# Residual encoder layer on eight cores: the first feed-forward's own-token down projection as three split products, eight modulation blocks computed on VectorE in later stages

## The chip, the cores and the metric

One Trainium2 chip, all eight NeuronCores. The 1024 tokens are cut into eight runs of 128 own tokens, one run for each core; every core runs the same program on its own tokens and reads all the weights from HBM for itself. No core waits for another. The metric is the device time of the slowest core in microseconds (us). A profiled execution has a span, from the first to the last instruction of the core that it shows; the span is a little shorter than the time.

## What is computed

One layer with three sublayers, each a norm, a modulation, a function, a second norm and a gated residual:

```python
mod = (silu(c) @ ada_w + ada_b).reshape(9, 1024)      # shift, scale, gate of 3 sublayers
def sublayer(x, i, fn):
    shift, scale, gate = mod[3*i], mod[3*i + 1], mod[3*i + 2]
    h = rms_norm(x, norm_pre[i]) * (1 + scale) + shift
    return x + RES_WEIGHTS[i] * gate * rms_norm(fn(h), norm_post[i])
x = sublayer(x, 0, swiglu(ffn1))      # (silu(h @ w_gate) * (h @ w_up)) @ w_down, 1024 -> 2816 -> 1024
x = sublayer(x, 1, token_mixer)       # w_in, depthwise conv (31 taps) and windowed attention, w_out
x = sublayer(x, 2, swiglu(ffn2))
```

All data is float32. The mixer looks 64 tokens back, so each core also carries 64 halo tokens through the first sublayer and the mixer's input.

## The kernel before

**Weights.** They arrive in blocks of 1 MB (`BLK`, 128 x 2048 float32), 113 of them, in one order that the list `STREAM` writes out by hand. They land in a ring of eight slots, `raw` (`RAW = 8`). SyncE's queue (L394 to L409) issues block n into slot n mod 8, after a wait for the release of block n - 8, strictly in order: a block whose slot is not free holds up all blocks behind it. A block is free once its last reader is done with it (`used`, L342, or a split's low part, or a modulation product).

**Products.** A float32 product on TensorE (PE) is done in one of two ways. Plain float32: `mm(out, x, w)`. Split: ScalarE (ACT) rounds a weight block to `w_hi` (`split_hi`, L453), VectorE (DVE) takes the rest, `w_lo` (`split_lo`, L764), into five slots (`WS`), the activations are split likewise, and PE sums hi x hi, hi x lo and lo x hi, each in one fp32r matmul.

**Stages.** A head (norm, first modulations), then `ffn1`: 22 units of 128 hidden features. In unit f PE does `gate_up(f)` (16 split steps), for odd f `halo_rows(f - 3)` (halo down projection, two units at once), then `own_rows(f - 2)`, the own tokens' down projection (L1385). Both down projections are plain float32 from `raw`. ACT and DVE do the activation (`gB`, `gs`, `th`, `sg`, `us`, `act1`) in between, the splits of the next `gu` block, and DVE also 16 modulation blocks of `ADA1`. Then the mixer: `w_in` tiles on PE, 93 conv taps on DVE in two dependent chains (`conv_taps`), attention, the layer norm of the conv, `w_out` (`out_rows`), `residual(1)`, `third_input()`. Then `ffn2`: 11 units of 256 hidden features, all products split: two `g2` blocks and one `dn1` block a unit, `act_rows` (transposes of the last unit's activation, wait on `a2_r`) and `down2(f - 1)`.

**Modulation.** A block of `ada` gives 256 of the 9 x 1024 modulation values. It is computed either on DVE (`ada`, L775: two products with `silu_c` of 128 x 1024 with an accumulated sum) or on PE (`group_mm`, 16 narrow matmuls, then a copy by ACT in `group_rows` and `group_cols`). `ROW_MODS` lists what PE does, `GROUPS` in which groups.

## Time and profile before

| what | before |
|---|---|
| time, median of 2 runs | 411.74 us (409.81 to 413.68) |
| the profiled execution's own time | 409.81 us |
| its span, slowest core (core 7) | 407.9 us |
| spans of the eight cores | 403.3 to 407.9 us |
| busy PE, weight load, DVE, ACT | 369.4, 285.5, 285.3, 193.8 us |
| DMA | 120.35 MB, 295 GB/s over the span |

PE is the TensorE matmul, PEld its weight load, which runs beside it. Matmul ends are modelled, so a busy PE is not PE at its peak; the distance between the starts of matmuls in a row says what one costs. The chain of waits follows the work back from the last instruction, at each step to what released it. In a timeline, a bracket behind an instruction gives the idle time of its engine just before it and what ended it.

### The profile page before, as it was taken

What the parts mean: (1) busy time and instruction counts of PE and PEld (TensorE: products, weight loads), DVE (VectorE), ACT (ScalarE), POOL (GpSimd) and SP (SyncE); (2) the same over time, 40 slices, a digit from 0 to 9 for tenths busy, and PEclk for the clock granted to TensorE, in tenths of its full rate; (3) what the DMA queues carried; (4) which work ended last, traced back from release to release, by engine and by line L of the source; (5) the groups of instructions that cost most, each with busy time, mean ns of one, the idle gap of its engine ahead of it and who ended that gap; (6) DMA issues with size and microseconds to landing.
All of it is one profiled execution on the core that took longest, in us unless ns stands there. A gap on an engine that the chain in (4) does not pass through costs nothing.

```text
span 407.9 us, 6520 instructions; the slowest of 8 cores (403.3 to 407.9 us)
## 1 busy us (share of the span) xinstructions
PE 369.4 (91%) x2060; PEld 285.5 (70%) x2060; DVE 285.3 (70%) x538; ACT 193.8 (48%) x303; POOL 13.1 (3%) x32
## 2 busy tenths in 40 slices
PE   3724999999999999999996999999899999899993
PEld 1413897787687686787646999954567877687872
DVE  2456673977678769769256879976427799979873
ACT  5333662433333433420368542374538666667741
POOL 2000000000000000000000802000000000000000
PEclk9955599999999999999996999999889999999998
DMA  7999999959999999999999558919999999999501
GB/s 200 317 350 345 337 337 340 333 172 314 336 347 343 351 342 340 347 322 321 349 348 334 185 206 267 344 48 314 334 340 339 349 349 347 341 349 310 200 0 51
DMA packets 17026, 120.35 MB, mean 295 GB/s; under 512 B 1889, under 2 KB 2017, under 8 KB 2530
## 3 DMA queue, kind: packets, MB, share of 16 engines
q1 hardware_dynamic: 16994, 119.95, 86.9%
q8 instruction: 17, 0.28, 0.3%
q14 instruction: 15, 0.12, 0.1%
HBM read 119.42 MB, written 0.52 MB: 294 GB/s over the span
## 4 chain that ended last, share of the span: by engine, by line
PE 78%; DVE 9%; issue 4%; DMA 4%; ACT 3%; SPq 1%; DVEq 0%; ACTq 0%
PE pgu L1339 18%; PE py L1392 10%; PE pgu L1337 7%; PE pgu L1511 5%; PE ph L1404 5%; PE pgu L1467 5%; PE pgu L1468 4%; PE pgu L1472 4%; DMA raw<-ada 4%; PE py L1542 3%; PE py L1369 2%; PE py L1371 2%; PE py L1370 2%; PE ph L1268 1%; PE ph L1262 1%
## 5 line engine op out<-in xcount | busy, mean ns | idle before, releaser
L767 DVE TENSOR_TENSOR w_lo<-raw,w_hi 128x2048 fp32r<-128x2048 f32 x53 | 120.3, 2285 | 13.0 <-ACT w_hi L461 13.0
L1339 PE MATMUL pgu<-h,w_hi 128*128 128x384 f32 x352 | 114.7, 391 | 8.1 <-DVE w_lo L773 8.1
L461 ACT ACTIVATE w_hi<-raw 128x2048 fp32r<-128x2048 f32 (+1 forms) x57 | 104.0, 1849 | 6.1 <-DMA raw<-gu 5.0
L1337 PE MATMUL pgu<-h,w_lo 128*128 128x192 f32 x308 | 80.1, 260 | 0.0
L1339 PEld LDWEIGHTS pgu<-h,w_hi 128*128 128x128 f32 x352 | 66.9, 195 | 12.7 <-issue 12.7
L782 DVE SCALAR_TENSOR_TENSOR raw<-raw,silu_c 128x1024 f32<-128x1024 f32 x40 | 48.5, 1220 | 22.6 <-DMA raw<-ada 22.6
L1337 PEld LDWEIGHTS pgu<-h,w_lo 128*128 128x128 f32 x308 | 60.9, 198 | 0.0
L1392 PE MATMUL py<-raw,hf_buf 128*128 128x512 f32 x88 | 42.4, 606 | 0.1
L1511 PE MATMUL pgu<-work,raw 128*128 128x192 f32 (+1 forms) x224 | 34.9, 319 | 1.7 <-ACT work L540 1.7
L1511 PEld LDWEIGHTS pgu<-work,raw 128*128 128x128 f32 x224 | 34.6, 196 | 1.9 <-issue 1.9
L1467 PE MATMUL pgu<-w_hi,h 128*128 128x512 f32 x88 | 35.8, 407 | 0.0
L1468 PE MATMUL pgu<-w_lo,h 128*128 128x512 f32 x88 | 34.4, 391 | 0.0
L1392 PEld LDWEIGHTS py<-raw,hf_buf 128*128 128x128 f32 x88 | 15.6, 189 | 20.2 <-issue 20.2
L568 ACT ACTIVATE th<-gs 128x192 f32<-128x192 f32 x22 | 8.0, 364 | 45.4 <-DVE gs L918 45.4
L1472 PE MATMUL pgu<-w_hi,h 128*128 128x512 f32 x88 | 27.1, 390 | 0.0
L564 ACT ACTIVATE gB<-pgu 128x192 f32<-128x192 f32 x22 | 7.2, 329 | 35.2 <-PE pgu L1339 35.0
L1404 PE MATMUL ph<-raw,hf_buf 128*64 128x512 f32 x88 | 21.3, 605 | 0.0
L1467 PEld LDWEIGHTS pgu<-w_hi,h 128*128 128x128 f32 x88 | 16.5, 188 | 3.9 <-issue 0.8
L1472 PEld LDWEIGHTS pgu<-w_hi,h 128*128 128x128 f32 x88 | 16.5, 188 | 3.7
L1468 PEld LDWEIGHTS pgu<-w_lo,h 128*128 128x128 f32 x88 | 16.6, 188 | 3.0
L1369 PE MATMUL py<-w_hi,act 128*128 128x512 f32 x44 | 17.4, 395 | 0.1
L1371 PE MATMUL py<-w_hi,act 128*128 128x512 f32 x44 | 17.1, 389 | 0.0
(216 smaller groups left out, 441.8 us busy)
## 6 DMA issues: line engine op xcount, KB each, us to landing
raw<-ada SPq DMA_DIRECT2D x36, 1024.0 KB, 14.2
raw<-gu SPq DMA_DIRECT2D x22, 1024.0 KB, 14.8
raw<-dn SPq DMA_DIRECT2D x22, 1024.0 KB, 15.4
raw<-g SPq DMA_DIRECT2D x22, 1024.0 KB, 14.4
raw<-w_in SPq DMA_DIRECT2D x7, 1024.0 KB, 10.7
raw<-w_out SPq DMA_DIRECT2D x4, 1024.0 KB, 10.8
x_own_sb<-x_own SPq DMA_DIRECT2D x1, 512.0 KB, 4.9
y<-x_own_sb SPq DMA_DIRECT2D x2, 256.0 KB, 2.1
```

Source lines behind the costliest of these rows:

```text
L461: act_fn(split_of(b)[0][:, first:end], src[:, first:end], ACT.Copy).then_inc(hi_r, 1)
L767: TTo(lo, raw_at(b)[0], hi.bitcast(F32), ALU.subtract).then_inc(lo_r, 1)
L782: STT(half, half, 1.0, silu_c[:, :], ALU.mult, ALU.mult, accum_out=modacc[:, m, j:j + 1]).then_inc(ada_used, 1)
L1337: mm(to, wlo[:, w], h_hi, start=False, stop=False)
L1339: last = mm(at, whi[:, w], h_k, start=k == 0, stop=k == KT - 1)
L1369: mm(py[:, d], a_hi, hi[:, d], start=first and i == 0, stop=False)
L1392: last = mm(py[:, d], act1(f)[:, HALO:T], w[:, d], start=f == 0, stop=f == NF - 1)
L1404: last = mm(ph[n * HALO:(n + 1) * HALO, 0:512], act1(f + i)[:, 0:HALO], w[:, n * 512:(n + 1) * 512], start=f + i == 0, stop=f + i == NF - 1)
L1467: mm(bank(f % 2), hv[:, k, 0:OWN], hi[:, i, :], start=k == 0, stop=False)
L1468: mm(bank(f % 2), hv[:, k, 0:OWN], lo[:, i, :], start=False, stop=False)
L1472: last = mm(bank(f % 2), hv[:, k, OWN:2 * OWN], hi[:, i, :], start=False, stop=k == KT - 1)
L1511: last = mm(bank(ti % 4)[:, at], w[:, k * P:(k + 1) * P], h2[:, k, at], start=k == 0, stop=k == KT - 1)
```

## The change

In `ffn1` the weights of the own-token down projection are split too: 11 more blocks go through `split_hi` and `split_lo`, the activation of each unit is split by a copy on ACT (`act1_hi`) and a subtraction on DVE (`act1_lo`), and `own_rows` does three fp32r products for each half instead of one float32 product. `halo_rows` stays in float32. The `dn0` blocks stand one unit earlier in `STREAM`. Four of the 16 modulation blocks leave `ffn1` (the list `LATE`) and are computed by DVE just before `residual(1)`; the four blocks of modulation 8 go from PE (group 2, which is gone) to DVE, one in each of the first four units of `ffn2`. The split of block `g2 (1, 1)` moves on DVE from behind the attention into the conv taps, that of `dn1 (0)` from ahead of `residual(1)` into the first unit of `ffn2`. A `keep_busy` of three float32 matmuls, whose result nobody reads, stands where two blocks of group 2 were. Some scratch buffers change their homes (not shown in full).

```diff
-ROW_MODS = {0: (0, 1, 2, 3), 5: (0, 1, 2, 3), 6: (2, 3), 7: (2, 3), 8: (0, 1, 2, 3)}
+ROW_MODS = {0: (0, 1, 2, 3), 5: (0, 1, 2, 3), 6: (2, 3), 7: (2, 3)}
 PAIR = 2 * P
...
-def unit_steps(f):
-
-    todo = unit_blocks(0, f)
-    early = todo[:1] if f == 0 else []
-    return early, todo[len(early):]
-
-
 def unit_down(f):
 
-    if f == NF - 1:
-        return [("dn", 0, NF // 2 - 1)]
-    return [("dn", 0, f // 2 - 1)] if f % 2 == 0 and f else []
+    return [("dn", 0, f // 2)] if f % 2 else []
...
 GATE2 = 6
-ADA1_AT = 4
 ADA2 = ada_blocks(6, 7)
 ADA0 = ada_blocks(0, 1)
-ADA1 = [[]] * ADA1_AT + spread(ada_blocks(2, 3, 4) + ADA2[0:2] + ADA2[4:6], NF - 1 - ADA1_AT) + [[]]
-GATE1, GATE_2 = ada_blocks(5), ada_blocks(8)
+ADA1_UNITS = (2, 4, 6, 8, 10, 12, 14, 15, 16, 18, NF - 2, NF - 1)
+ADA1 = [[b for b, u in zip(ada_blocks(2, 3, 4), ADA1_UNITS) if u == f] for f in range(NF)]
+LATE = ADA2[0:2] + ADA2[4:6]
+GATE1 = ada_blocks(5)
+ADA8 = [[b] for b in ada_blocks(8)] + [[]] * (NU - ADA)
...
-GROUPS = [GATE1, ADA2[2:4] + ADA2[6:8], GATE_2]
+GROUPS = [GATE1, ADA2[2:4] + ADA2[6:8]]
 MIX = [*GROUPS[0], ("in", 0), ("in", 1), ("in", 2), ("in", 3), ("g2", 0, 0), ("g2", 0, 1), ("in", 4), ("g2", 1, 0), ("in", 5),
-       ("g2", 1, 1), ("in", 6), ("out", 2), ("out", 3), ("out", 0), ("out", 1), ("dn", 1, 0), *GROUPS[1], *GROUPS[2]]
+       ("g2", 1, 1), ("in", 6), GROUPS[1][0], *LATE[:3], ("out", 2), ("out", 3), ("out", 0), ("out", 1), *GROUPS[1][1:], LATE[3], ("dn", 1, 0)]
 
 STREAM = [ADA0[n] for n in (0, 4, 1, 5, 2, 6)] + [("gu", 0), ADA0[7], ADA0[3], ("gu", 1)]
 for unit in range(NF):
     STREAM += unit_down(unit) + unit_blocks(0, unit) + ADA1[unit]
 STREAM += MIX
 for unit in range(NU):
-    STREAM += [b for b in unit_blocks(1, unit) if b not in MIX]
+    STREAM += ADA8[unit] + [b for b in unit_blocks(1, unit) if b not in MIX]
 AT = {b: n for n, b in enumerate(STREAM)}
-WEIGHTS = [b for b in STREAM if b[0] not in ("ada", "in", "out") and b[:2] != ("dn", 0)]
+WEIGHTS = [b for b in STREAM if b[0] not in ("ada", "in", "out")]
 WN = {b: n for n, b in enumerate(WEIGHTS)}
...
 EARLY = ("g2", 1, 0)
-AHEAD = (EARLY, ("g2", 1, 1), ("dn", 1, 0))
+AHEAD = (EARLY, ("g2", 1, 1))
...
         cacc = sb("cacc", [P, CT, OWN])
+        mod_rows = ((cacc[:, :, :].rearrange("p c t -> p (c t)"), hf_buf[:, 0:D // 2]),
+                    (x_halo[:, 0:D // 2], x_halo[:, D // 2:D]))
 
         q_buf = hf_buf[:, 0:512].rearrange("p (c g t) -> p c g t", c=2, g=4)
         v_tok = hf_buf[:, 512:768].rearrange("p (c d) -> p c d", c=2)
         k_buf, v_buf = gB, uB
-        ln_r, ln_var = sb("ln_r", [P, OWN]), sb("ln_var", [P, OWN])
+        ln_r, ln_var = th[:, 0:OWN], sg[:, 0:OWN]
         dist = sb("dist", [P, 2, P])
...
                 a.wait_ge(row_mm, PE_ADAS.index(GROUPS[0][2 * half + 1]) + 1)
-                a.wait_ge(ada_used, 2 * len(DVE_ADAS))
-                at = slice(half * 512, (half + 1) * 512)
-                act_fn(mod_rows[:, at], (ph[:, 512:1024], bank(3))[half], ACT.Copy).then_inc(grp_r, 1)
+                act_fn(mod_rows[0][half], (ph[:, 512:1024], bank(3))[half], ACT.Copy).then_inc(grp_r, 1)
 
             def group_rows(g):
 
                 a.wait_ge(row_mm, PE_ADAS.index(GROUPS[g][-1]) + 1)
-                a.wait_ge(col_mm, ADA + g)
-                width = PAIR * len(GROUPS[g])
-                act_fn(mod_rows[:, 0:width], (None, pgu, ph)[g][:, 0:width], ACT.Copy).then_inc(grp_r, 1)
+                act_fn(x_halo[:, :], pgu[:, 0:PAIR * len(GROUPS[g])], ACT.Copy).then_inc(grp_r, 1)
...
+            def act1_hi(f):
+
+                a.wait_ge(a_r, f + 1)
+                act_fn(act1_split(f)[0], act1(f)[:, HALO:T], ACT.Copy).then_inc(act1_hi_r, 1)
+
             def ffn1():
                 for f in range(NF):
-                    todo = unit_steps(f)
                     G, up = bank(2 * (f % 2)), bank(2 * (f % 2) + 1)
-                    for b in todo[0] if f == 0 else []:
+                    if f == 0:
+                        split_hi(("gu", 2))
+                    for b in unit_down(f):
                         split_hi(b)
+                    if f:
+                        act1_hi(f - 1)
                     a.wait_ge(gate_mm, f + 1)
...
                     act_fn(th[:, 0:T], gs[:, :], ACT.Tanh, scale=0.5).then_inc(th_r, 1)
-                    for b in todo[0] if f else []:
-                        split_hi(b)
                     a.wait_ge(up_mm, f + 1)
                     if f:
                         a.wait_ge(u_sum, f)
                     act_fn(uB[:, :], up[:, T:2 * T], ACT.Copy).then_inc(uB_r, 1)
-                    for b in todo[1]:
-                        split_hi(b)
+                    if f + 3 < NF:
+                        split_hi(("gu", f + 3))
+                act1_hi(NF - 1)
                 load_table(ACT.Sqrt)
...
             load_table(ACT.Sqrt)
-            split_hi(("dn", 1, 0))
             post_norm(1)
...
+            def act1_lo(f):
+
+                dve.wait_ge(act1_hi_r, f + 1)
+                hi, lo = act1_split(f)
+                TTo(lo, act1(f)[:, HALO:T], hi.bitcast(F32), ALU.subtract).then_inc(act1_lo_r, 1)
+
             def ffn1():
-                late = []
                 for f in range(NF):
-                    todo = unit_steps(f)
                     G, up = bank(2 * (f % 2)), bank(2 * (f % 2) + 1)
-
+                    halves = [(b, r) for b in ADA1[f] for r in range(2)] if f < NF - 1 else []
+                    if f + 2 < NF:
+                        split_lo(("gu", f + 2))
                     dve.wait_ge(gB_r, f + 1)
                     TTo(gs[:, :], G[:, 0:T], gB[:, :], ALU.add).then_inc(g_sum, 1)
-                    for b in late + (todo[0] if f == 0 else []):
+                    if f:
+                        act1_lo(f - 1)
+                    for b in unit_down(f):
                         split_lo(b)
-                    late = todo[1]
-                    halves = [(b, r) for b in ADA1[f] for r in range(2)] if f < NF - 2 else []
-                    for b, r in halves[:-1]:
+                    for b, r in halves:
                         ada(b, r)
-                    if f == NF - 4:
+                    if f == NF - 2:
                         gate_diag(0)
...
                     STT(act1(f), us[:, :], 0.5, sg[:, 0:T], ALU.mult, ALU.mult).then_inc(a_r, 1)
-                    for b, r in halves[-1:]:
-                        ada(b, r)
+                act1_lo(NF - 1)
...
                             act2_lo(f - 1)
-                    if f == 2:
-                        modulation(8, 0, KT, 2)
+                    adas(ADA8[f])
                     if f == GATE2 - 1:
...
             ffn1()
-            adas(ADA1[NF - 2])
+            adas(ADA1[NF - 1])
             halo_gate()
...
             glu(3)
+            conv_taps(8)
+            split_lo(("g2", 1, 1))
             conv_taps(TAPS * CT)
...
             weights(1)
-            split_lo(("g2", 1, 1))
             dve.wait_ge(lroot_r, 1)
...
             nc.vector.tensor_copy(gate_b[:, :], pgu[:, 1024:2048]).then_inc(gb_r, 1)
-            split_lo(("dn", 1, 0))
+            adas(LATE)
             residual(1)
...
+            def keep_busy(dst, count):
+
+                for _ in range(count):
+                    mm(dst[:, 0:2 * P], ident[:, :], dist[:, :, :].rearrange("p c k -> p (c k)"), start=True, stop=True)
+
             def halo_total(n):
...
-                w = dn_half(f)
-                pe.wait_ge(a_r, f + 1)
+                b = ("dn", 0, f // 2)
+                wait_split(pe, b)
+                pe.wait_ge(act1_lo_r, f + 1)
+                (hi, lo), (w_h, w_l) = act1_split(f), halves(b)[f % 2]
                 for n in range(2):
                     d = slice(n * 512, (n + 1) * 512)
-                    last = mm(py[:, d], act1(f)[:, HALO:T], w[:, d], start=f == 0, stop=f == NF - 1)
+                    mm(py[:, d], hi, w_h[:, d], start=f == 0, stop=False)
+                    mm(py[:, d], hi, w_l[:, d], start=False, stop=False)
+                    last = mm(py[:, d], lo, w_h[:, d], start=False, stop=f == NF - 1)
                     if f == NF - 1:
...
                         down2(f - 1)
-                    else:
-                        group_mm(2, range(3, 4))
-                    if f == 1:
-                        group_down(2)
                     if f == GATE2:
...
             group_down(1)
-            group_mm(2, range(0, 2))
+            keep_busy(ph, 3)
             pe.wait_ge(gb_r, 2)
             transposes(2)
-            pe.wait_ge(mods_r, mods_at(7))
-            group_mm(2, range(2, 3))
             ffn2()
```

Three places of the new order, as the compiled programs have it.

VectorE from the end of the mixer to the first unit of `ffn2`, before. L1182 copies the mixer's gate, L973 begins `residual(1)`, L902 ends the input of `ffn2`, L959 and L963 are the activation of unit 0:

```order
L1182 COPY gate_b<-pgu 128x1024
L767 TENSOR_TENSOR w_lo<-raw,w_hi 128x2048
L973 TENSOR_SCALAR mean<-half_ssq 128x1
...
L902 TENSOR_TENSOR h<-hf_buf,h 128x2x128 x4
L959 SCALAR_TENSOR_TENSOR sg<-th,pgu 128x256
L963 SCALAR_TENSOR_TENSOR a_f<-sg,pgu 128x256
```

The same place now:

```order
L1187 COPY gate_b<-pgu 128x1024
L782 SCALAR_TENSOR_TENSOR raw,modacc<-raw,silu_c 128x1024 x4
L809 SCALAR_TENSOR_TENSOR modcol<-modacc,cols_sb 128x4
L782 SCALAR_TENSOR_TENSOR raw,modacc<-raw,silu_c 128x1024 x4
L809 SCALAR_TENSOR_TENSOR modcol<-modacc,cols_sb 128x4
L813 SCALAR_TENSOR_TENSOR amul<-modcol,cols_sb 128x4
L977 TENSOR_SCALAR mean<-half_ssq 128x1
...
L902 TENSOR_TENSOR h<-hf_buf,h 128x2x128 x4
L767 TENSOR_TENSOR w_lo<-raw,w_hi 128x2048
L782 SCALAR_TENSOR_TENSOR raw,modacc<-raw,silu_c 128x1024 x2
L963 SCALAR_TENSOR_TENSOR sg<-th,pgu 128x256
L967 SCALAR_TENSOR_TENSOR a_f<-sg,pgu 128x256
```

The eight products of `LATE` now stand ahead of `residual(1)` in place of one split, and a split and two products ahead of the first activation of `ffn2`.

SyncE's queue from the mixer's last `w_in` block on, before (the eight `ada` rows are groups 1 and 2):

```order
L409 DMA raw<-w_in 128x2048
L409 DMA raw<-w_out 128x2048 x4
L409 DMA raw<-dn 128x2048
L409 DMA raw<-ada 128x2048 x8
L409 DMA raw<-g 128x2048 x2
```

The same now:

```order
L409 DMA raw<-w_in 128x2048
L409 DMA raw<-ada 128x2048 x4
L409 DMA raw<-w_out 128x2048 x4
L409 DMA raw<-ada 128x2048 x4
L409 DMA raw<-dn 128x2048
L409 DMA raw<-ada 128x2048 x2
L409 DMA raw<-g 128x2048 x2
```

By `STREAM`, the first four `ada` blocks here are group 1's first and three of `LATE`. The second four are the other three of group 1 and the last of `LATE`; with eight slots they go into the slots of the first four, in that order.

VectorE in the conv, behind the last gated tile (L1109, now L1113), before:

```order
L1109 SCALAR_TENSOR_TENSOR x_halo_sb<-sg,pgu 128x192
L1110 TENSOR_SCALAR x_halo_sb<-x_halo_sb,cols_sb 128x64
L1096 TENSOR_SCALAR cacc<-x_halo_sb,cols_sb 128x128
L1096 TENSOR_SCALAR x_halo_sb<-x_halo_sb,cols_sb 128x128
L1099 SCALAR_TENSOR_TENSOR cacc<-x_halo_sb,cols_sb,cacc 128x128
```

And now, eight taps later:

```order
L1103 SCALAR_TENSOR_TENSOR x_halo_sb<-x_halo_sb,cols_sb 128x128
L767 TENSOR_TENSOR w_lo<-raw,w_hi 128x2048
L1103 SCALAR_TENSOR_TENSOR cacc<-x_halo_sb,cols_sb,cacc 128x128
```

The split of `g2 (1, 1)` now stands among the taps; before, it stood behind the softmax's division (L1142).

## Rows read from the trace of the kernel before

**Rows 1.** The page's first line.
```profile
span 407.9 us, 6520 instructions; the slowest of 8 cores (403.3 to 407.9 us)
```

**Rows 2.** Busy time by stretch, with granted PE clock, DMA share and rate.
```profile
49.00:207.00 158.00, 157.93 (x854) 119.91 (x854) 110.94 (x188) 59.17 (x90) 0.00 (x0) 1.00 0.97 327
287.00:300.00 13.00, 11.65 (x121) 7.44 (x120) 6.11 (x20) 6.11 (x12) 0.00 (x0) 0.74 0.99 338
```

**Rows 3.** Chain of waits, first feed-forward: first and last of ten like pieces.
```profile
58.69 1.72 PE py L1392 x4
...
191.26 1.72 PE py L1392 x4
```

**Rows 4.** Timeline of PE and its weight loads, a split down projection of ffn2.
```profile
377.65 0.19 PEld L1369 LDWEIGHTS py<-w_hi,act 128*128 128x128 f32 x1
377.88 0.39 PE L1369 MATMUL py<-w_hi,act 128*128 128x512 f32 x1
...
380.60 0.39 PE L1467 MATMUL pgu<-w_hi,h 128*128 128x512 f32 x1
```

**Rows 5.** Timeline of DVE in a unit of ffn1.
```profile
110.41 2.28 DVE L767 TENSOR_TENSOR w_lo<-raw,w_hi 128x2048 fp32r<-128x2048 f32 x1
112.61 1.22 DVE L782 SCALAR_TENSOR_TENSOR raw<-raw,silu_c 128x1024 f32<-128x1024 f32 x1
113.75 0.35 DVE L928 SCALAR_TENSOR_TENSOR sg<-th,gs 128x192 f32<-128x192 f32 x1
```

**Rows 6.** Chain of waits at the end of the conv taps.
```profile
260.84 0.36 DVE cacc L1099
...
261.50 0.88 DVE work L1125 x2
```

**Rows 7.** Timeline of DVE, end of the mixer.
```profile
269.37 2.28 DVE L767 TENSOR_TENSOR w_lo<-raw,w_hi 128x2048 fp32r<-128x2048 f32 x1
273.29 0.29 DVE L1165 TENSOR_SCALAR ln_var<-ph 128x128 f32<-128x128 f32 x1 [1.63 <-ACT x_halo_sb L741]
...
279.08 1.22 DVE L1182 COPY gate_b<-pgu 128x1024 f32<-128x1024 f32 x1
...
287.10 0.15 DVE L973 TENSOR_SCALAR mean<-half_ssq 128x1 f32<-128x1 f32 x1 [3.03 <-ACT work L621]
...
293.53 0.75 DVE L873 TENSOR_SCALAR work<-x_own_sb,r_x 128x1024 f32<-128x1024 f32 x1
```

**Rows 8.** DMA issues of 225 to 262 us: count, size, us to landing.
```profile
raw<-g SPq DMA_DIRECT2D x1, 1024.0 KB, 5.9
```

**Rows 9.** Instructions on raw, 255 to 300 us: their DMAs' landing.
```profile
DMA to landing us min/median/max: 6.9/11.7/21.3
```

**Rows 10.** Chain of waits into ffn2 (L1208 transposes, L1467 first product).
```profile
297.39 1.79 PE pgu L1208 x8
299.18 1.00 PE ph L1262 x16
300.18 0.43 PE pgu L1467
```

**Rows 11.** Timeline of DVE in ffn2.
```profile
302.87 0.43 DVE L902 TENSOR_TENSOR h<-hf_buf,h 128x256 fp32r<-128x256 f32 x1 [0.78 <-ACT h L535]
...
306.97 0.42 DVE L963 SCALAR_TENSOR_TENSOR a_f<-sg,pgu 128x256 f32<-128x256 f32 x1
...
336.60 0.42 DVE L963 SCALAR_TENSOR_TENSOR a_f<-sg,pgu 128x256 f32<-128x256 f32 x1 [0.17 <-DVE sg L959]
...
340.13 4.49 DVE L767 TENSOR_TENSOR w_lo<-raw,w_hi 128x2048 fp32r<-128x2048 f32 x2 [0.58 <-ACT w_hi L461]
...
345.13 0.42 DVE L963 SCALAR_TENSOR_TENSOR a_f<-sg,pgu 128x256 f32<-128x256 f32 x1 [0.17 <-DVE sg L959]
...
355.22 0.42 DVE L963 SCALAR_TENSOR_TENSOR a_f<-sg,pgu 128x256 f32<-128x256 f32 x1 [0.17 <-DVE sg L959]
```

**Rows 12.** Stretches in which PE has gaps, and the end of the DMA.
```profile
265.00:270.00 5.00, 4.01 (x26) 3.00 (x25) 4.37 (x21) 3.71 (x17) 0.00 (x0) 1.00 0.10 39
290.00:295.00 5.00, 3.85 (x28) 3.21 (x32) 2.51 (x9) 3.88 (x6) 0.00 (x0) 0.71 0.99 331
355.00:360.00 5.00, 4.10 (x19) 3.47 (x20) 4.34 (x5) 3.54 (x3) 0.00 (x0) 1.00 1.00 349
380.00:385.00 5.00, 5.00 (x24) 3.96 (x23) 4.83 (x5) 2.54 (x3) 0.00 (x0) 1.00 0.55 210
```

## What the change does to the time: the prediction

> **What bounds the kernel now.** I read the busy time by stretch first, then the chain of waits, then the timelines of the engines at the places where the chain changes hands. The profiled execution has a span of 407.9 us [rows 1] and a time of 409.81 us; the median of the two runs is 411.74 us. The sum below is made against 409.81.
>
> In the first feed-forward PE is busy for 157.93 of 158 us at the full clock, while DVE has 110.94 us of work and the DMA share is 0.97 [rows 2]. The chain runs through PE alone there: two units take (191.26 - 58.69) / 9 = 14.73 us [rows 3]. So PE sets the pace, with DMA just behind it. In the conv taps the chain is on DVE until 261.50 us, when the attention's scores begin [rows 6]. From the mixer's end on it passes from `residual(1)` on DVE (287.10) over the normed input (293.53 to 294.28) [rows 7] to PE's transposes at 297.39 and the first product of the second feed-forward at 300.18 [rows 10]. PE comes 3.1 us later than DVE there, since it does modulation blocks first. In that feed-forward a unit takes PE and DVE nearly the same: from one activation to the next it is 345.13 - 336.60 = 8.53 us, in which DVE is idle for 0.58 us only [rows 11].
>
> **The down projection in ffn1.** Today one unit's `own_rows` takes 1.72 us [rows 3]. The split form is to be seen in the second feed-forward: twelve matmuls of 512 columns take 380.60 - 377.88 = 2.72 us, or 0.227 us each [rows 4]. Six of them are 1.36 us, so each unit saves 0.36 us, and 22 units **7.9 us**. This needs the engines that feed it to keep up. The average unit then takes 14.73 / 2 - 0.36 = 7.0 us. DVE has, for each unit, one `gu` split of 2.2 us (112.61 - 110.41), and either a `dn` split of 2.2 us or a modulation block of 2 x 1.14 = 2.3 us (113.75 - 112.61 for one half) [rows 5], and five small operations of about 0.3 us with their gaps, together some 6.2 us. That fits, with 0.8 us to spare. DMA brings four blocks in two units instead of nearly five, and so has slack where today it has none. The last modulation block, behind the loop, has PE's last down projections beside it. I take the whole 7.9 us; if DVE did stall PE in some units, it would be half of that.
>
> **The split in the conv.** `split_lo` of `g2 (1, 1)` moves from 269.37, where DVE afterwards still idles 1.63 us until ACT's root comes [rows 7], into the taps, where DVE is the chain [rows 6]. There nothing hides it: **+2.2 us**. At its old place it had cost nothing, so nothing comes back.
>
> **The LATE blocks.** I keep the clock of before and add the shift of 7.9 - 2.2 = 5.7 us at the end. DVE is done with the gate's copy at 280.3 [rows 7]. Three blocks of 2.3 us end at 282.5, 284.8 and 287.1. But the ring has eight slots. By that order the third block of group 1 waits for the slot of the first LATE block, the fourth for that of the second, and the fourth LATE block for that of the third. They are issued at 282.6, 284.9 and 287.2. A lone block lands 5.9 us after its issue [rows 8], 6.9 at the least in the stretch next to it [rows 9]; I take 6.1, so 288.7. Behind it each needs 1.05 MB at 338 GB/s [rows 2], 3.1 us: 291.8 and 294.9. Only then can DVE do the fourth block and its modulation (2.7 us), until 297.6. `residual(1)` is queued behind it on DVE: it begins 10.5 us later than at 287.10, and ACT's root, the second norm and the normed input wait with it. The input is ready at 294.28 + 10.5 = 304.8. From transposes to first product, the two groups of work between them aside, I count 2.1 us (the first pair of transposes, ACT's modulation and its rounding). So the second feed-forward begins at 306.9 instead of 300.18: **+6.7 us**. The 3.1 us that PE had been late, and two modulation blocks less on PE, are in that.
>
> **The start of ffn2.** DVE today ends its input at 303.30 and the first activation at 307.39 [rows 11]. Now, with everything 6.7 us later, it has a `dn1` split, whose high part ACT can only make after its own input (to 311.5, then 2.2 us), and a block of modulation 8 (2.3 us) ahead of it. The activation, 1 us, ends at 317.0. That is 9.6 us later than today: **+2.9 us** beyond the late start. Then three units have a block each on a DVE that has 0.58 us of idle time in 8.53: between 10.2 us (all of it used) and 10.8 (none). I take 10.7, as the idle time is a wait for ACT, which waits for PE's transposes, which wait for DVE. `act_rows` waits for the activation, and with it the rest of the unit on PE. The fourth activation then ends at 317.0 + 32.1 = 349.1, today at 337.02 [rows 11]. Today's three units take 9.9 us on average, since PE has the copy and columns of group 2 in them, so this is **+2.5 us**. From there on nothing is changed: the next unit is 8.5 us in both, and that with the gate's diagonals 10.1 (355.22 - 345.13), on a DVE with no slack in either.
>
> **DMA at the end.** Its bytes are the same, but 33 blocks remain behind the fourth LATE block: 294.9 + 33 x 3.1 = 397.2, less 5.7, so 391.5 us, where today the last lands at about 382.7 [rows 12]. PE by then is at unit 10, which needs its last block at some 404. It is hidden, by more than 5 us.
>
> **Sum.** -7.9 + 2.2 + 6.7 + 2.9 + 2.5 = +6.4 us. The last three terms hang together: each holds only if the one ahead is passed on in full. Against 409.81 this is 416.2, against the median 418.1. I put the prediction between them, at **417.0 us**.
>
> **Rivals.**
>
> A. *The forecast*: 411.5 to 421 us, with its ends where the landing takes 5.9 or 6.9 us, a unit 10.2 or 10.8, and ffn1 gives 7.9 or half.
>
> B. *The LATE wait is shorter or hidden.* If the fourth block landed by 288, `residual(1)` would lose only some 3 us, and the start of the feed-forward nothing, since PE had 3.1 us to spare. The sum is then -7.9 + 2.2 + 0 + 2.9 + 2.5 = about 0: 408 to 411.5. For it: landings of 5.9 us exist [rows 8]. Against it: the block's issue itself waits for the third block's end, 287.1, the moment at which the residual could begin.
>
> C. *Faster by over 2%.* Only the first term comes, and DVE's 9.1 us of modulation 8 in the second feed-forward lies in idle time: 409.81 - 7.9 = 402. This needs DVE to have about 2 us a unit free; above 0.6 us a unit it decides against it, and the row shows 0.58 [rows 11].
>
> D. *The clock.* PE waits about 2 us in each of the first units, and for long ahead of the second feed-forward. The row of 290 to 295, with 3.85 of 5 us busy, shows a granted clock of 0.71, that of 265 to 270 with 4.01 and that of 355 to 360 with 4.10 show 1.00 [rows 12]. [...] If the clock fell to 1.2 GHz in four units, each would take 3 to 4 us more: 422 to 430. The page "TensorE: Matmul & The Clock Gate" of the Trainium skill ("HAM oscillation — how this bites in real kernels") says that a loop whose bursts are separated by waits can fall to the half clock at each wait. The trace agrees in part: the stretch with the longest gap lost the clock, those with short ones did not.
>
> E. *Weight loads.* The split form loads weights six times a unit, plain float32 four. Were a load of 0.19 us [rows 4] not beside the matmul, `own_rows` would take 6 x (0.19 + 0.227) = 2.5 us, 22 x 0.8 = 17 us more: 428 or above. The starts 0.227 us apart leave no room for that. The Trainium skill's "Perfetto Trace Analysis" (Identifying the Most-Contended Engine) says to judge PE by the busy share of weight loads, and not by that of matmuls. By it the change would add work to PE: 2 x 0.19 us a unit, 8 us in all; the spacing in this trace speaks for the columns instead.
>
> **How the numbers follow.** Chances: A 0.56, B 0.15, C 0.08, D 0.18, E 0.03. Of A about a fifth lies beyond 2%, which is about what a measurement of this kernel can tell from no change (419.9 us on the median). So: faster 0.08, within 2% 0.60, slower 0.32. The range for 8 in 10 leaves out C and the upper half of D with E: 407 to 424 us.
>
> **What would show it.** Right: pieces of `own_rows` in the chain of 1.4 us and a first feed-forward of about 150 us; the conv's end 5.7 us earlier than now, not 7.9; DVE waiting for DMA of `ada` for some 7 us ahead of `residual(1)`; the first product of the second feed-forward at 300 to 302; activations 10 to 11 us apart in its first four units. Wrong: `residual(1)` before 285, or activations 8.6 us apart, would make B or C of it; a clock of under 0.9 between 300 and 345 D; starts of L1404 to L1406 over 0.3 us apart E.

## The result and the profile after

| what | after |
|---|---|
| time, median of 13 runs | 428.05 us; beside it the kernel before, 409.74 us |
| ratio | 1.0413 (95% interval 1.0377 to 1.045): slower, by 16.9 us on 409.74 |
| the profiled execution | 427.09 us; span 425.3 us on core 0 (416.3 to 425.3 us) |

The forecast was 417 us, between 407 and 424. Some of the runs below fell on two chips on which most cores stood at a granted clock near 0.81 for most of the second half, and where the kernel before took 446.2 and 428.8 us. On the other chips it took 413 to 415 us. Times are compared only with the kernel before on the same chip.

The changed kernel by stretch (busy us of PE, PEld, DVE, ACT, POOL, then granted clock, DMA share, GB/s; [rows 2, 12] for the kernel before):

```profile
49.00:200.00 151.00, 149.09 (x881) 125.58 (x881) 128.29 (x202) 84.07 (x125) 0.00 (x0) 0.99 0.98 310
263.00:268.00 5.00, 4.73 (x18) 3.86 (x19) 3.04 (x15) 2.77 (x11) 0.00 (x0) 0.50 0.46 192
295.00:300.00 5.00, 1.06 (x6) 1.09 (x6) 4.38 (x14) 1.21 (x2) 0.00 (x0) 0.50 0.98 333
325.00:330.00 5.00, 2.95 (x15) 2.18 (x14) 4.83 (x8) 0.91 (x2) 0.00 (x0) 1.00 0.02 5
355.00:360.00 5.00, 5.00 (x18) 3.96 (x17) 4.43 (x4) 4.69 (x4) 0.00 (x0) 0.72 1.02 344
```

PE has gaps ahead of the stretches from 263 and 295 us and a half clock in them; and from 325 to 330 us, with blocks still to come, nothing moves on DMA. The chain of waits in `ffn1`, a start for each product of `own_rows` (against [rows 3]):

```profile
67.08 0.43 PE py L1404
...
73.29 0.23 PE py L1404
73.52 0.24 PE py L1405
73.76 0.23 PE py L1406
...
192.34 0.43 PE py L1404
```

Six products take 1.4 us, and two units (192.34 - 67.08) / 9 = 13.92 us instead of 14.73. The chain at the mixer's end (against [rows 7, 10]):

```profile
277.76 1.22 DVE gate_b L1187
278.98 4.59 DVE raw L782 x8
...
283.76 2.39 DVE raw L782 x4
286.22 8.11 DMA raw<-ada
...
294.42 2.39 DVE raw L782 x4
...
297.34 0.17 DVE mean L977
...
298.94 3.54 PE ph L1278 x16
302.48 2.77 PE ph L1245 x6
...
307.35 0.47 PE pgu L1481
```

(In this view `raw L782` counts two entries for each product, the product and the reading of its sum: x4 is one block.) The fourth LATE block is on its way for 8.11 us, and `residual(1)` begins 19.6 us behind the copy of `gate_b`, before 8.0. Behind it PE's group columns (L1278) and `keep_busy` (L1245) run at half clock, and the transposes start when `keep_busy` is done, at 305.25, 0.9 us behind the normed input on DVE (to 304.32). What `keep_busy` costs was not tried by itself. Last, three timelines in `ffn2`: SP's queue, ACT's splits and DVE's activations.

```profile
296.87 18.16 SPq L409 DMA_DIRECT2D raw<-g  x2
316.99 0.33 SPq L409 DMA_DIRECT2D raw<-dn  x1
327.58 0.33 SPq L409 DMA_DIRECT2D raw<-ada  x1
328.00 0.86 SPq L409 DMA_DIRECT2D raw<-g  x2
```

```profile
338.06 1.91 ACT L461 ACTIVATE w_hi<-raw 128x2048 fp32r<-128x2048 f32 x1 [4.71 <-DMA raw<-g]
...
350.18 1.91 ACT L461 ACTIVATE w_hi<-raw 128x2048 fp32r<-128x2048 f32 x1 [3.25 <-DMA raw<-g]
```

```profile
328.02 0.42 DVE L967 SCALAR_TENSOR_TENSOR a_f<-sg,pgu 128x256 f32<-128x256 f32 x1 [0.17 <-DVE sg L963]
...
338.67 0.42 DVE L967 SCALAR_TENSOR_TENSOR a_f<-sg,pgu 128x256 f32<-128x256 f32 x1 [0.17 <-DVE sg L963]
...
352.43 0.42 DVE L967 SCALAR_TENSOR_TENSOR a_f<-sg,pgu 128x256 f32<-128x256 f32 x1 [0.17 <-DVE sg L963]
```

SP issues the last block of modulation 8 at 327.58, when DVE has used the second one (to 327.5); the `g` block queued right behind it is ready for ACT only at 338.06. The `g` blocks behind the third one are issued at 338.24, when DVE has used it, and the first of them is ready at 350.18. Units 1 and 2 take 10.65 us, unit 3 takes 13.76; on the eight cores of this execution unit 3 takes 11.4 to 14.0 us. Set against the kernel before, point by point along the chain (core 0 against core 7):

| stretch | before | after | difference, running sum |
|---|---|---|---|
| to the end of `ffn1` | 208.56 | 200.51 | -8.05 |
| to `glu(3)` | 35.1 | 37.8 | +2.75, -5.3 |
| to the first scores (`alibi`) | 17.9 | 20.0 | +2.2, -3.1 |
| to the copy of `gate_b` | 17.6 | 19.4 | +1.8, -1.3 |
| to `residual(1)` | 8.0 | 19.6 | +11.6, +10.2 |
| to the first product of `ffn2` | 13.1 | 10.0 | -3.1, +7.2 |
| to its first activation | 7.2 | 10.4 | +3.2, +10.4 |
| three units | 29.6 | 35.1 | +5.4, +15.8 |
| two more units | 18.6 | 20.1 | +1.5, +17.3 |
| to the end | 52.3 | 52.3 | 0 |

The two cores are those with the latest end, and they differ from the others in the first two rows. In the kernel before `residual(0)` begins at 208.58 us on core 7 and at 205.10 to 206.42 on the other seven; in the changed kernel it begins at 198.72 to 201.18. From the middle of the eight cores to the middle `ffn1` gains 5.1 us (205.6 to 200.5), and the way from there to `glu(3)` loses about 1.0 us instead of 2.75.

### The profile page after: what moved, and what is told of

Same layout as the page of the kernel before. It is cut to its first block, busy times and chain, and to the rows that moved or that the text cites. A ratio compares the mean times of both kernels' runs of the same rounds, so it can differ in the third digit from the quotient of the medians.

```text
span 425.3 us, 6611 instructions; the slowest of 8 cores (416.3 to 425.3 us)
## 1 busy us (share of the span) xinstructions
PE 362.6 (85%) x2030; PEld 295.2 (69%) x2030; DVE 322.6 (76%) x587; ACT 217.6 (51%) x335; POOL 13.8 (3%) x32
## 4 chain that ended last, share of the span: by engine, by line
PE 48%; DMA 23%; DVE 14%; issue 8%; ACT 5%; SPq 1%; DVEq 0%; ACTq 0%
PE pgu L1349 14%; DMA raw<-dn 7%; DMA raw<-gu 6%; PE pgu L1347 6%; DMA raw<-ada 5%; DMA raw<-g 5%; PE ph L1418 5%; DVE raw L782 4%; DVE w_lo L767 3%; PE py L1404 3%; ACT w_hi L461 3%; PE py L1405 2%; PE py L1406 2%; PE pgu L1481 2%; PE pgu L1482 2%
## 5 line engine op out<-in xcount | busy, mean ns | idle before, releaser
L767 DVE TENSOR_TENSOR w_lo<-raw,w_hi 128x2048 fp32r<-128x2048 f32 x64 | 145.7, 2287 | 19.3 <-ACT w_hi L461 19.1
L461 ACT ACTIVATE w_hi<-raw 128x2048 fp32r<-128x2048 f32 (+1 forms) x68 | 125.2, 1859 | 31.3 <-DMA raw<-g 16.4
L1349 PE MATMUL pgu<-h,w_hi 128*128 128x384 f32 x352 | 103.8, 361 | 8.1 <-DVE w_lo L773 8.1
L1349 PEld LDWEIGHTS pgu<-h,w_hi 128*128 128x128 f32 x352 | 65.6, 191 | 9.0 <-issue 8.1
L782 DVE SCALAR_TENSOR_TENSOR raw<-raw,silu_c 128x1024 f32<-128x1024 f32 x48 | 56.8, 1222 | 18.6 <-DMA raw<-ada 18.6
L1347 PEld LDWEIGHTS pgu<-h,w_lo 128*128 128x128 f32 x308 | 59.6, 193 | 1.0 <-issue 1.0
L1481 PE MATMUL pgu<-w_hi,h 128*128 128x512 f32 x88 | 36.4, 414 | 0.5 <-ACT h L531 0.5
L1521 PEld LDWEIGHTS pgu<-work,raw 128*128 128x128 f32 x224 | 35.1, 199 | 1.9 <-issue 1.9
L1486 PE MATMUL pgu<-w_hi,h 128*128 128x512 f32 x88 | 28.7, 409 | 0.0
L1404 PE MATMUL py<-w_hi,act 128*128 128x512 f32 x44 | 19.0, 431 | 1.9 <-DVE w_lo L767 1.9
L554 ACT ACTIVATE act<-hf_buf 128x128 fp32r<-128x128 f32 x22 | 6.7, 303 | 21.7 <-DVE hf_buf L941 21.7
L1406 PE MATMUL py<-w_hi,act 128*128 128x512 f32 x44 | 17.7, 403 | 0.0
L1379 PE MATMUL py<-w_hi,act 128*128 128x512 f32 x44 | 17.6, 400 | 0.1
L1405 PE MATMUL py<-w_lo,act 128*128 128x512 f32 x44 | 17.7, 403 | 0.0
## 6 DMA issues: line engine op xcount, KB each, us to landing
raw<-w_out SPq DMA_DIRECT2D x4, 1024.0 KB, 14.7
```

Source lines behind the costliest of these rows:

```text
L461: act_fn(split_of(b)[0][:, first:end], src[:, first:end], ACT.Copy).then_inc(hi_r, 1)
L767: TTo(lo, raw_at(b)[0], hi.bitcast(F32), ALU.subtract).then_inc(lo_r, 1)
L782: STT(half, half, 1.0, silu_c[:, :], ALU.mult, ALU.mult, accum_out=modacc[:, m, j:j + 1]).then_inc(ada_used, 1)
L1347: mm(to, wlo[:, w], h_hi, start=False, stop=False)
L1349: last = mm(at, whi[:, w], h_k, start=k == 0, stop=k == KT - 1)
L1404: mm(py[:, d], hi, w_h[:, d], start=f == 0, stop=False)
```

## Experiments

Numbers of units and stretches are of single cores where a core is named. Ratios are to the kernel before on the same chip, with 95% intervals; a difference to the changed kernel is one of ratios, from different chips unless it is said.

**The changed kernel again, as a control.**

> The changed kernel itself, as the control for the three others of this call, since the kernel before took 429 us on one chip and 446 us on another where it took 410 us when this change was timed: the granted clock stood at 0.81 for most of ffn2 on cores there. If the clock only stretches what TensorE does, the stalls of the changed kernel cover part of it: ratio to the kernel before 1.03 to 1.045 on a chip like the first, 1.01 to 1.03 on one with cores at 0.81.

Measured: 1.0384 (1.0309 to 1.0459). In the profiled execution its cores end between 416.2 and 428.1 us, and differ in unit 3 most: 11.4 us on core 0, 12.7 on core 1, 14.2 on core 2.

**Undo the split alone.** `own_rows` in float32, no split of the `dn0` blocks nor of the activation, 12 blocks in `ffn1` (shortened):

```diff
-                    mm(py[:, d], hi, w_h[:, d], start=f == 0, stop=False)
-                    mm(py[:, d], hi, w_l[:, d], start=False, stop=False)
-                    last = mm(py[:, d], lo, w_h[:, d], start=False, stop=f == NF - 1)
+                    last = mm(py[:, d], act1(f)[:, HALO:T], w[:, d], start=f == 0, stop=f == NF - 1)
```

> Undoes the split alone: own_rows() of ffn1 in fp32 again, no split of the down blocks and of the activation, all else as in the changed kernel, so 12 blocks of modulation in ffn1. Theory F (as I forecast: TensorE bounds ffn1, and 1.4 us instead of 1.72 us a unit for the own rows are the gain): a pair of units goes from 13.4 to 14.1 us or more, ffn1 ends 7 to 8 us later, time 5 to 8 us above the changed kernel. Theory G (the gain came from the four blocks that left ffn1, since ffn1 was held by transfers; e6 with the split and 16 blocks had pairs of 13.9 to 14.2 us): the pair stays within 0.2 us of 13.5 and the time within 2 us.

**The split alone**: the kernel before with the whole `ffn1` code of the change, but with its 16 modulation blocks there.

```diff
-ADA1 = [[]] * ADA1_AT + spread(ada_blocks(2, 3, 4) + ADA2[0:2] + ADA2[4:6], NF - 1 - ADA1_AT) + [[]]
+ADA1_UNITS = (2, 4, 5, 6, 8, 9, 10, 12, 13, 14, 16, 17, 18, 19, NF - 2, NF - 1)
+ADA1 = [[b for b, u in zip(ada_blocks(2, 3, 4) + ADA2[0:2] + ADA2[4:6], ADA1_UNITS) if u == f] for f in range(NF)]
```

> From the kernel before: only the first part of the change, the own-token down projection of ffn1 in three split products, with all 16 blocks in ffn1 and modulation 8 on TensorE as before. Theory F (TensorE bounds ffn1 and the split saves 0.8 us a pair): a pair at 13.9 to 14.2 us, time 5 to 8 us below the kernel before, ratio 0.980 to 0.988. Rival B (transfers bound ffn1 once TensorE is quicker, 14.7 to 15.1 us a pair): ratio 0.998 to 1.010.

Measured: 1.0507 (1.0444 to 1.057) for the first, 4 to 5 us above the changed kernel on the same chip, and 1.0079 (1.0063 to 1.0095) for the second, on the chip of 428.8 us: slower than the kernel before, not faster. `ffn1` from 60 to 190 us, in turn the kernel before, the changed kernel, plain rows with 12 blocks, split rows with 16:

```profile
60.00:190.00 130.00, 130.00 (x707) 98.67 (x706) 98.05 (x163) 46.03 (x68) 0.00 (x0) 1.00 1.00 334
```

```profile
60.00:190.00 130.00, 130.00 (x790) 110.68 (x790) 113.76 (x180) 71.77 (x105) 0.00 (x0) 1.00 0.96 313
```

```profile
60.00:190.00 130.00, 130.00 (x711) 99.18 (x710) 88.51 (x137) 48.93 (x73) 0.00 (x0) 1.00 0.92 302
```

```profile
60.00:190.00 130.00, 129.98 (x786) 110.24 (x787) 119.30 (x188) 69.10 (x101) 0.00 (x0) 1.00 0.99 331
```

And the start of `residual(0)` over the eight cores of each, in the same order, with the middle (median) in brackets: 205.1 to 208.6 (205.6), 199.3 to 202.5 (201.1), 206.2 to 209.1 (207.6), 204.6 to 209.8 (207.5). Neither half alone brings it forward; both together do, by 4.5 us here and 5.1 in the profiled execution of the result. With the split alone DMA stays near its rate (331 GB/s on this core), and the chain of waits has a `raw<-ada` transfer of 8.02 us in it. With fewer blocks alone DMA falls to a share of 0.92. Inside the stage the units do get quicker by that: from the third activation to the 21st two units take 14.2 to 14.4 us on the eight cores, in the kernel before 14.7 to 15.0, in the changed one 13.7 to 14.0. So the transfers held PE back in the kernel before too; the rest of the stage takes this gain back, where exactly was not followed. The four LATE blocks had to leave `ffn1` for the split to pay, and what they cost elsewhere is its price. The next run puts them back, with modulation 8 left on DVE in `ffn2`:

```diff
-ADA1 = [[b for b, u in zip(ada_blocks(2, 3, 4), ADA1_UNITS) if u == f] for f in range(NF)]
+ADA1 = [[b for b, u in zip(ada_blocks(2, 3, 4) + ADA2[0:2] + ADA2[4:6], ADA1_UNITS) if u == f] for f in range(NF)]
...
-            adas(LATE)
```

> From the changed kernel: the four late blocks are used in ffn1 again (16 blocks there instead of 12); modulation 8 stays on VectorE in ffn2. Theory L (the late blocks cost 10 to 12 us between the copy of gate_b and residual(1), and ffn1 has room on all engines): a pair of units of ffn1 stays at 13.9 to 14.2 us, residual(1) follows the copy by 8 us, and the time falls by 10 to 12 us, to 417. Rival B (ffn1 is bound by transfers: 16 instead of 12 of its blocks, 4.6 MB a pair at 325 GB/s is 14.8 us): ffn1 gives its 8 us back, 5 us above that, 422 to 425.

Measured: 1.0156 (1.0136 to 1.0176) against the 428.8 us of that chip. Its `ffn1` reached `residual(0)` at 205.8 to 210.6 us, as in the run with the split alone: theory B for `ffn1`. Both theories' times were reckoned for the full clock, and neither can be read here. The changed kernel was not run on that chip, so what the blocks cost at their late place is not read from this time.

**The fourth LATE block behind the residual.**

```diff
-            adas(LATE)
+            adas(LATE[:3])
             residual(1)
             third_input()
+            adas(LATE[3:])
```

> Only the place of the fourth late modulation block changes: its two products come after residual(1) and third_input() instead of ahead of them. Its transfer takes the ring slot of the third late block, so it is issued when the third has been used (286.1 us in the changed kernel) and lands 8.2 us later. Theory R (this landing holds residual(1) and all behind it): residual(1) starts at about 287 us instead of 297.3, the fourth block still lands at about 294, the first product of ffn2 moves from 307.4 to about 300, and the time falls by 6 to 7.5 us, to 421 (1.025 times the kernel before). Rival H (something later is waited for anyway: the split of the first down block, the ring of ffn2): the wait moves behind, the first product gains, but the activations of units 2 and 3 stay where they were; time falls by under 2 us.

> The kernel of e1 once more: only the fourth late block moved behind third_input(). Theory R: residual(1) 8.3 us behind the copy instead of 18 to 20, first product 5 to 7 us earlier, time 5 to 7 us below the changed kernel (ratio to the kernel before 1.022 to 1.027). Rival H (given back in units 1 to 3, where slots are freed no earlier): 3 us or less, ratio 1.032 or more.

Measured: the first fell on the chip of 446.2 us (443.4); the second 1.0268 (1.0211 to 1.0325), 5 to 6 us below the changed kernel (its two intervals are 1.0377 to 1.045 and 1.0309 to 1.0459, and the second overlaps). `residual(1)` follows the copy by 8.3 us (276.33 to 284.62, core 2), a gain of about 10. DVE and, in the second fence, ACT then show why half of it is given back:

```profile
284.62 0.15 DVE L977 TENSOR_SCALAR mean<-half_ssq 128x1 f32<-128x1 f32 x1
...
293.20 0.15 DVE L837 TENSOR_SCALAR var<-ssq 128x1 f32<-128x1 f32 x1 [5.02 <-ACT root L466]
```

```profile
290.65 1.02 ACT L494 ACTIVATE x_halo_sb<-pgu 128x1024 f32<-128x1024 f32 x1 [5.11 <-PE pgu L1273]
```

ACT copies group 1's rows ahead of the norm's squares, and group 1's last block is in the same ring: it waits for the second LATE block's slot. The wait moves from DVE to ACT, but shorter: the time falls as theory R said, and part of the gain is given back as rival H said. Units 2 and 3 take 11.35 and 13.86 us on this core, though here no stretch of 5 us between 285 and 385 us has a DMA share under 0.98. So a stop of the transfers is not all that holds unit 3.

**Modulation 8's products first in each unit**, ahead of the unit's splits on DVE; nothing is added or removed:

```diff
                 for f in range(NU):
+                    adas(ADA8[f])
                     for n, b in enumerate(unit_blocks(1, f)):
...
-                    adas(ADA8[f])
```

> In each of the first four units of ffn2 VectorE makes the two products of modulation 8 ahead of the unit's splits instead of behind them, so that their ring slots come free some 7 us earlier. Theory S (unit 3 starves because the issue of the fourth block of modulation 8, and the g and down blocks queued behind it on SP, wait for the use of the second one at 327.4 us): unit 3 falls from 13.8 to about 10.7 us, the transfer share at 325 to 330 us is no longer 0.02, and the time falls by 3 to 4.5 us, to 424. Rival W (splits that come 2.4 us later make TensorE wait for w_lo instead): units 1 to 3 at 11 us or more each, time the same or 1 to 3 us slower.

> The kernel of e4 once more: modulation 8's products ahead of each unit's splits. Theory S (slot of the second block frees 7 us earlier, so the blocks behind it on SP are issued earlier): unit 3 at 10.7 us instead of 11.4 to 14.9, units 1 and 2 at 10.2, and no fall of the clock behind it; time 3 to 5 us below the changed kernel, ratio to the kernel before 1.027 to 1.032. Rival W (the wait moves to the splits): 1.035 or more.

Measured: first 443.5 beside 446.2 us; then 1.02 (1.012 to 1.028), about 8 us below the changed kernel. The stretch without transfers is gone, and unit 3 takes 10.73 us (core 0; DMA share and rate are the last two numbers):

```profile
325.00:330.00 5.00, 3.53 (x16) 2.63 (x15) 5.00 (x6) 3.95 (x4) 0.00 (x0) 1.00 1.03 347
```

```profile
332.45 0.42 DVE L967 SCALAR_TENSOR_TENSOR a_f<-sg,pgu 128x256 f32<-128x256 f32 x1 [0.17 <-DVE sg L963]
...
343.18 0.42 DVE L967 SCALAR_TENSOR_TENSOR a_f<-sg,pgu 128x256 f32<-128x256 f32 x1 [0.17 <-DVE sg L963]
```

It is 10.7 us on all eight cores, units 1 and 2 are 10.1 to 10.2, and unit 5 is 10.1 to 10.2. The 8 us are twice what I had expected, since it is the late cores, with 12.7 to 14.2 us in unit 3 and 12 in unit 5, that set the time. Theory S holds for unit 3; its time was too small by half.

**DVE's work in `ffn2` made small.**

```diff
-                half = src[:, r * D:(r + 1) * D]
+                width = 16 if m == 8 else D
+                half = src[:, r * D:r * D + width]
```

> Leaves work out: the eight products of modulation 8 run over 16 of their 1024 columns, so the last gate is not the reference's; transfers, waits and slot releases stay. Theory V (VectorE is the bound of the first units: 10.66 us a unit with 0.4 us idle, of which 2.4 us are these products): units 1 and 2 fall to 8.5 to 8.9 us, the first activation comes 2.3 us earlier, and because slots come free earlier unit 3 falls from 13.8 to under 10: time falls by 9 to 12 us, to 417. Rival M (the transfers set the pace): units 1 and 2 stay at 9.9 or more and unit 3 keeps 12 or more, ScalarE waiting for the g blocks; time falls by 3 us or less.

> The kernel of e2_mod8_tiny once more, beside three others on another chip (leaves work out: the eight products of modulation 8 run over 16 of 1024 columns). Theory V (VectorE bounds the first units of ffn2): units 1 and 2 at 8.5 to 8.9 us, unit 3 under 10, time 9 to 12 us below the changed kernel's 428, to 417. Rival M (the transfers set the pace): units 1 and 2 at 9.9 or more, unit 3 at 12 or more, 425 or more.

Measured: 443.6 us beside 446.2, and 0.9983 (0.9971 to 0.9994) of 428.8 us. Both chips held the clock low in this stage, and the 9 to 12 us of theory V can't be read there. The units of the first (core 1) say more:

```profile
315.39 0.42 DVE L968 SCALAR_TENSOR_TENSOR a_f<-sg,pgu 128x256 f32<-128x256 f32 x1
323.99 0.42 DVE L968 SCALAR_TENSOR_TENSOR a_f<-sg,pgu 128x256 f32<-128x256 f32 x1 [0.17 <-DVE sg L964]
```

Unit 1 falls from 10.65 to 8.60 us, by 2.05 of the 2.3 us of the products left out: DVE was its bound (8.6 to 8.7 on the eight cores; 9.6 to 9.9 on the second chip, at a granted clock of 0.81). Theory V ends there: unit 2 took 9.7 us, and unit 3 10.4 on this core and up to 13.4 on others, although nearly all of DVE's added work was gone. What is left there fits the transfers, rival M.

**The conv's split back behind `weights(1)`.**

```diff
-            conv_taps(8)
-            split_lo(("g2", 1, 1))
             conv_taps(TAPS * CT)
...
             weights(1)
+            split_lo(("g2", 1, 1))
```

> Undoes one part: the low half of g2(1,1) is split behind weights(1) again, not inside the convolution taps. Theory P (the 2.29 us lie on VectorE's path to the first scores, and the stretch behind ran at half the granted clock because TensorE had waited longer): the first alibi comes 2.2 us earlier, the granted clock at about 260 to 266 us is 1.00 again, and the time falls by 2.2 to 4 us, to 424 to 426. Rival Q (clock and wait are not tied): 2.2 us at most, clock in that stretch still 0.5. Rival Z (the later landing of the fourth late block swallows it): time the same.

> The kernel of e3 once more: only the split of g2(1,1) back behind weights(1). Theory P (2.2 us on VectorE's path, and 1.2 us more because TensorE's gap ahead of the mean halved its clock): first alibi 1.9 to 2.2 us earlier, from there to the copy of gate_b 17.6 instead of 18.2 to 18.9 us as in c2, time 2 to 3.4 us below the changed kernel. Rival Z (the landing of the fourth late block, issued when the third is used, follows all of it): still 2 to 3.4 us, since that chain starts at the copy; if it started elsewhere, 0.

Measured: 448.9 beside 446.2 us; then 1.0354 (1.0285 to 1.0423), 1 to 2 us below the changed kernel, with intervals that overlap. The traces are clearer. From the first scores to the copy of `gate_b` it is 17.61 to 17.65 us on the eight cores, 18.15 to 19.4 on the sixteen cores of the changed kernel's two traces, 17.6 before the change. Windows of core 0, this kernel and then the changed one, and the latter's timeline of PE in the profiled execution:

```profile
257.00:262.00 5.00, 4.34 (x29) 3.38 (x27) 4.26 (x21) 4.44 (x20) 0.00 (x0) 1.00 0.02 3
```

```profile
257.00:262.00 5.00, 2.38 (x11) 2.42 (x12) 3.26 (x15) 3.74 (x19) 0.00 (x0) 0.71 0.74 254
```

```profile
262.86 2.04 PE L1588 MATMUL ph<-cacc,ones 128*128 128x128 f32 x8 [3.44 <-ACT cacc L724]
```

With the split in the taps PE is done before the conv is, waits 3.4 us, and then goes on at a granted clock of 0.5, that is 1.2 GHz. On the eight cores this wait is 2.15 to 4.85 us, and each shows a granted clock of 0.51 to 0.83 from 260 to 265 us; with the split back behind `weights(1)` each shows 1.00.

**Versions meant to beat both.** First the two moves on DVE shown above, together.

> Two moves on VectorE at once, nothing removed: the fourth late block's products behind third_input(), and modulation 8's products ahead of each unit's splits. Theory R and S together: the first product of ffn2 22 us behind the copy of gate_b instead of 29.5, unit 3 at 10.7 instead of 13.8 us: 7 plus 3 to 4.5 us, so about 417 to 418 (1.02 times the kernel before). Rival H (the wait moves on to the first down block of ffn2, whose transfer stands behind the fourth late block, or to the first g blocks): 421 to 425.

> The kernel of c1 once more beside the changed kernel. Its cores at full clock ended 10.7 to 11.6 us before those of the changed kernel. Theory R and S: 8 to 11 us below the changed kernel of this call. Rival H (waits that only move): 4 us or less below it.

Both moves together: 0.991 (0.9891 to 0.993) of 428.8 us on the one chip, 1.0203 (1.0128 to 1.0278) on another, no better than the 1.02 of modulation 8 first alone, and about 7 us below the changed kernel on the same chip, where 8 to 11 were expected. The two gains do not add. On core 0 the first activation ends 34.93 us behind the copy, 38.36 with modulation 8 first alone, but unit 3 takes 12.17 us again, not 10.73. In both DMA stands at its rate from 285 to 385 us (this kernel, then the other, core 0):

```profile
285.00:385.00 100.00, 83.82 (x383) 65.69 (x376) 78.32 (x101) 57.30 (x57) 0.00 (x0) 0.91 1.00 334
```

```profile
285.00:385.00 100.00, 83.00 (x372) 66.63 (x373) 81.39 (x103) 58.28 (x58) 0.00 (x0) 0.93 1.00 336
```

At 334 GB/s a block takes 3.1 us, so the four blocks that each of the first units brings along take 12.5 us, by estimate, and DVE would be done in 10.2. A unit that starts earlier then waits for its blocks. That fits all three kernels (the fourth block behind, modulation 8 first, both), but no run changes what is loaded here, so it is argued, not shown.

Then modulation 8 on TensorE again, as a third group:

```diff
-            keep_busy(ph, 3)
+            group_mm(2, range(0, 2))
             pe.wait_ge(gb_r, 2)
             transposes(2)
+            pe.wait_ge(mods_r, mods_at(7))
+            group_mm(2, range(2, 3))
```

> A version to beat both: ffn1 as in the changed kernel (split, 12 blocks); the fourth late block behind third_input(); g2(1,1) split behind weights(1); modulation 8 in a TensorE group again as before. Sum from cores at full clock: ffn1 -6 to -8 us, late transfers ahead of the mixer +2.7, three late blocks hidden behind the output rows 0, fourth block +2.4, first down block of ffn2 split later +2, against the kernel before: -1 to -3 us, ratio 0.992 to 0.998. If the first down block's transfer (now behind the fourth late block) holds unit 0: ratio 1.00 to 1.01.

1.0167 (1.0119 to 1.0215), where 0.992 to 1.01 was expected. Units 1 to 5 are as before the change, but the first activation comes 38.8 us behind the copy of `gate_b` (core 0), before the change 26 to 28. PE waits for group 2, whose blocks now stand at the end of the same queue, ahead of its transposes (core 0):

```profile
294.84 1.94 PE L1278 MATMUL ph<-raw,silu_pad 128*32 128x256 f32 x16 [3.85 <-DMA raw<-ada]
298.07 1.93 PE L1278 MATMUL ph<-raw,silu_pad 128*32 128x256 f32 x16 [1.29 <-DMA raw<-ada]
```

From here two orders changed, and then also two blocks less in the mixer:

```diff
-            group_mm(2, range(0, 2))
             pe.wait_ge(gb_r, 2)
             transposes(2)
...
-                        group_mm(2, range(3, 4))
+                        pe.wait_ge(mods_r, mods_at(7))
+                        group_mm(2, range(4))
...
-            group_rows(1)
             pre_norm(2)
+            group_rows(1)
```

> From c2 only the two orders (transposes ahead of group 2, norm squares ahead of group 1's rows); the fourth late block stays in the mixer's ring. If group 2 and group 1 held the norm input: copy of gate_b to first activation falls from 38.8 to 30 to 32 us (the fourth block's landing stays), time 6 to 8 us below c2's, ratio 0.997 to 1.002. Rival (the fourth block's landing held it): 2 us or less below c2's.

> From c2: 14 of the 16 blocks in ffn1, two late ones (both landed by the time VectorE asks), TensorE turns the norm input ahead of group 2 and makes all four blocks of group 2 behind unit 0 of ffn2, ScalarE does the norm's squares ahead of group 1's rows. If the ring was the whole loss: copy of gate_b to first activation 27 to 29 us as in the kernel before, ffn1 within 1.5 us of the changed kernel's, ratio to the kernel before 0.985 to 0.995. Rival (14 blocks already fill ffn1's transfers, as 16 did in e6): ffn1 ends 4 to 5 us later than with 12, ratio 0.995 to 1.005.

1.0211 (1.0151 to 1.0271) and 1.0089 (1.005 to 1.0128). The first activation came 30.8 to 32.7 and 29.7 to 30.1 us behind the copy, some 8 us earlier than in the version before, but unit 1 then took 16 to 17 and 13 us: group 2's four blocks hold four of the eight slots until unit 0 is through, and the `g` blocks queue behind them. And with 14 blocks `residual(0)` begins at 203.2 to 206.9 us (middle 205.6), 4.5 us later than with 12: the rival.

Last, one block of group 2 in each of the first four units:

```diff
-                        group_mm(2, range(4))
+                        group_mm(2, range(f, f + 1))
```

> From c3: ScalarE copies group 1's rows ahead of the norm's squares again, and each block of modulation 8 is loaded and multiplied on TensorE in its own unit of ffn2 (0 to 3), so no ring slot is held over. The path behind the copy of gate_b: first activation 24 to 28 us instead of 29.7 in c3, units 0 to 3 at 11.4, 10.6, 9.4, 9.4 us. Sum against c3 3 to 5 us less: ratio to the kernel before 0.997 to 1.002. Rival (the products of TensorE in PE-bound units cost their full 0.9 us each and the norm's reorder gives nothing, since the transfers of ffn2's first blocks are late): ratio 1.006 or more.

1.0139 (1.0072 to 1.0206), where 0.997 to 1.002 was hoped for and the rival had 1.006 or more. The first activation is 26.7 us behind the copy (core 0), as wished, but units 3 and 5 take 12.5 and 12.7 us; ACT waits up to 4.45 us for `g` blocks there. On the chips with the full clock no version beats the kernel before, and the nearest is at +0.9%. Only both moves together are ahead of it, by 0.9%, on the chip of 428.8 us.

## Why the prediction was wrong

The step that failed is the way into the second feed-forward and through its first units: the first product was put at 300 to 302 us and came at 307.35, and "three units at 10.7" came as 10.65, 10.65 and 13.76. Term by term:

- **ffn1**: -8.05 against -7.9 us on the two cores of the table, but that close is luck of the pair: the middle of the eight cores gains 5.1. That PE alone sets the pace there was half right. Two units took 14.7 to 15.0 us before, 14.2 to 14.4 with the plain product and 12 blocks, and 13.7 to 14.0 with both parts, so the transfers held part of it. That the four blocks had to leave is shown by the two undone halves.
- **The split in the conv**: +2.2 us came. *Failed*: that this was all of it. PE's wait that it makes costs another 0.6 to 1.8 us by the half clock behind it; with the split at its old place this is gone on all eight cores.
- **The LATE blocks**: right in the mechanism, too small in size. `residual(1)` is 11.6 us later behind the copy, forecast 10.5, on the landing of the block whose slot waits for the third; 8.11 us of transfer, forecast 7.7. From the normed input to the first product it is 3.0 us, forecast 2.1, as `keep_busy` ends 0.9 us behind that input. From the copy to the first product the loss is 11.6 - 3.1 = 8.5 us, forecast 6.7. With what was gained and lost ahead of it the running sum at the first product is +7.2 us, where the forecast's own terms give -7.9 + 2.2 + 6.7 = +1.0.
- **First activation**: +3.2, forecast +2.9.
- **Units of ffn2**: the 10.65 us of two units are right, forecast 10.7, and they are DVE's bound, as the first unit with the products left out shows. *Failed*: "three units at 10.7". The third to hold a block on DVE took 13.76 us. I had followed the ring in the mixer, where it gave the 10.5 us, but not in `ffn2`, where I took DMA as hidden because its last byte would be in time. (It came at about 401 us, forecast 391.5.) An average over 33 blocks says nothing about a hole in the middle. The release of modulation 8's second block, last in DVE's unit, is ahead of its fourth block and three others on SP, and the third's of the next. With these releases moved forward the unit is 10.7 us on all eight cores. That it was 13.9 us without a hole when the stage began earlier says that the rate of the transfers is near too.
- **Not forecast**: +2.75 us ahead of `glu(3)` on these cores (1.0 in the middle of the eight), where ACT waits 2.81, 1.93 and 2.37 us for `g` blocks. I kept the mixer's front as it was, though the order of its blocks in `STREAM` had changed. This was only read from the trace, not tried.
- **The clock**: rival D expected it to fall in units 1 and 2 and to cost 3 to 4 us in each. On cores 0 and 3 the granted clock stays at 1.00 there. On cores 4, 6 and 7 it falls for some 4 us, to 0.50, behind PE's wait at the first activation, which is 2.06 to 2.09 us, and on cores 1, 2 and 5 behind the next such wait, 2.04 to 2.07 us (here core 7):

```profile
315.35 0.41 PE L1461 MATMUL pgu<-ident,a_f 128*128 128x128 f32 x2 [2.09 <-DVE a_f L967]
```

```profile
318.00:320.00 2.00, 2.00 (x6) 1.62 (x5) 1.86 (x1) 1.83 (x2) 0.00 (x0) 0.50 1.02 360
```

  Units 1 and 2 still take 10.65 us on these cores, at most 10.9, as DVE is the bound. So D's fall came on some cores, and its price did not. What the clock did cost on core 0 stands behind the longer waits: 0.50 from 295 to 305 us, 0.66 at 340 to 345 and 0.72 at 355 to 360, at +1.5 us for two units. "TensorE: Matmul & The Clock Gate" of the Trainium skill (HAM oscillation) describes a loop in which a wait for a transfer brings the half clock back for the next burst; the trace agrees for the wait at the conv's end on all eight cores.

The forecast summed to 6.4 us; 16.9 came by the ratio, 17.3 on the two cores of the table. Of the missing 10.9 on these cores, the three units are 2.9, the mixer's front 2.75, the clock 3.3 in two places (1.8 in the mixer, 1.5 in units 4 and 5), the way from the copy to the first product 1.8, smaller terms the rest. That the split in the conv, the LATE landing and the DVE bound of the units carry the loss was right, and so was the direction.

## What to carry to other kernels

When a change moves work that frees a ring slot, follow every slot of the ring to its next user, in each stage, before calling the transfers hidden. A block used late does not only wait for itself: with one queue in strict order it holds all that stand behind it, and here moving two products to the front of each of four units, with no work less, was worth half of the loss. Then reckon the rate too: two such moves together gave no more than one. Where two engines are both near full, test each half of a change alone: here neither half brings `ffn1` to an earlier end by itself. And look at all cores before a term is called right: the slowest core before and the slowest after can differ by 3 us in a stage for reasons of their own.

## What was not expected of the hardware

- The same program stood at a granted clock near 0.81 through whole stages on some chips, and at 1.00 on others: 428.8 or 446.2 us against 410 to 415. Within one execution of the split alone a unit of `ffn2` took 9.4 us on core 2, at 0.81, and 8.5 on core 1, at 1.00. On the chip of 428.8 us the kernel with both moves was 0.991 of the kernel before, on another 1.0203. A likely reason, not tried, is that a stall on DVE or DMA costs less where PE is slow anyway. Such a ratio belongs to a chip's clock.
- A wait of PE of 2.15 to 4.85 us in the mixer was followed by the half clock on all eight cores (on core 0, behind 3.44 us, 0.50 from 263 to 268), while of two waits of PE in the first units of `ffn2`, 1.75 to 2.18 us each, one was followed by it on six cores and none on cores 0 and 3. The length of the wait alone does not tell which.
